# Key projections ahead of the value projections, two pairs' levels inside the latter, and one block solve on VectorE

## The chip, the cores and the metric

The kernel runs on all 8 cores of one Trainium2 chip; each core is given its own part of the sequence and runs the same program with its own data. The metric is the device time of the slowest core in microseconds (us). In a core, TensorE (PE) multiplies, VectorE (DVE), ScalarE (ACT) and GpSimd (POOL) work elementwise, and SyncE (SP) issues most transfers. Each engine goes through its own list of instructions in order; semaphores tie the lists together.

## What is computed

One decoder layer. What matters here is its RWKV-7 half: projections of the normed input, a state recurrence over time for 8 heads (4 pairs), and beside it a sliding-window attention; the output projection and a gated ConvFFN follow.

```python
h = _rmsnorm(x, P['norm_pre_mix']) * (1.0 + sc1) + sh1     # sc1, sh1, ... from silu(c) @ w_ada + b_ada
p_rwkv, q, k, v = split(h @ P['w_in'])
xm = p + (prev - p) * P['rwkv_mu']                         # each row mixed with the one before it
r, k, v, wd, ad, gd = split(xm)
def step(S, inp):                                          # scan over time, per head
    r_t, w_t, k_t, v_t, kk_t, a_t = inp
    sa = einsum('bhvk,bhk->bhv', S, -kk_t)
    S = S * w_t + sa[..., None] * (kk_t * a_t) + v_t[..., None] * k_t
    return S, einsum('bhvk,bhk->bhv', S, r_t)
```

## The kernel before

Everything is float32. The program of a core has these stages, which PE goes through in turn:

1. **Projections** (`SEQ`). Nine 128-column chunks of `w_in` are projected over all 1026 columns of the input (`step`, L567, 8 steps to a projection; a projection is P0 to P8). P0 gives the low-rank inputs. In `FULL` a key chunk and a value chunk of the same head pair alternate: P1 key 0, P2 value 0, P3 key 1, and so on. Between the steps stand, placed by `between_steps`, the other pieces of work. `ada` and `turn` (L499, L507) make a group of modulation values, of which DVE does the rest (`modulation`). `D`, `A` (L583) and `N` (L594) are the decay, rate and key-norm jobs of a pair, with work of ACT before or behind each. `V` (L589) turns the values of a pair to be spilled to HBM by POOL (`v_spill`). `lm` (L544, two units to a pair) makes the 64x64 triangular matrices of the pair's 16 chunks; DVE and ACT take the result out of PSUM (`lm_out`, `solves_out`).
2. On DVE, `shift` mixes a projected chunk with its neighbours. `prepare` (L1452 to L1466) and `keys_scaled` (L1471 to L1483) build the scaled keys of a pair and signal `prepared`. `blocks_out` (L1505 to L1510) takes the 16x16 diagonal blocks out of the pair's matrices.
3. **Inversion** of the triangular matrices. `solve` (L415, L417) inverts the 16x16 blocks, 28 small dependent instructions, on POOL, and signals `solved`. `spread` (DVE, L1520 to L1524) lays them out. Then come four *levels* on PE, each with an evacuation behind it: `y1` and `x1` (L641, 128 matmul records of 32x32 each, two passes of 64), `y2` (L645) and `w2` (L649), 64 each. A level waits for the evacuation of the one before it.
4. **The last stretch before the recurrence** (`POST`): 11 small projections (`small`, L670, two of them 260 columns wide, the others 134), reads of keys (`rbk`), rotary turns, attention (`scores`, `probs`, `pturn`, `values`), transposed keys (`keys`, L755), and, before the change, units `lm` 6 and 7, all levels of all pairs, and the last `blocks`.
5. The recurrence over 16 chunks (it begins with L830), output projection and FFN; the change doesn't touch these.

The lists of all engines are read off `SEQ` and `POST`, so an item that moves there moves on PE, ACT and DVE at once. POOL has its own loop: for each pair, wait for the values, spill them, then solve. Results of PE lie in eight PSUM banks: a projection uses three (`job_set` alternates between two sets), `lm` uses 6 and 7, `ada` bank 7.

Of the kernel before, what the change touches and what calls it, by code (L numbers as in the profile page):

```python
# [23 lines left out]
P = 128  # L24
D = 1024
# [34 lines left out]
FULL = (12, 4, 8, 5, 9, 6, 10, 7, 11)  # L60
# [40 lines left out]
def between_steps():  # L101

    then = {(0, 3): ada_items(0), (0, 4): [("turn", 0)], (0, 5): ada_items(1), (0, 6): [("turn", 1)], (1, 2): [("bias", 0)], (2, 0): [("tanh", 0)]}
    for j in range(NJ):
        k, v, g = 1 + 2 * j, 2 + 2 * j, ADA_FIRST + 2 * j
        lm = [[("lm", 2 * (j - 1) + x)] if j else [] for x in range(2)]
        then[k, 1] = ada_items(g)
        then[k, 3] = [("turn", g)]
        then[k, 4] = [("V", j - 1)] if j else []
        then[k, 6] = lm[0]  # L110
        then[v, 0] = then.get((v, 0), []) + ada_items(g + 1) + [("D", j)]
        then[v, 2] = [("turn", g + 1), ("A", j)]
        then[v, 3] = lm[1] + [("square", j)]
        then[v, 5] = ([("blocks", j - 1)] if j else []) + [("N", j)]
    return then


def schedule():

    then, seq = between_steps(), []  # L120
    for n in range(len(FULL)):
        for k in range(KD):
            seq += [("step", KD * n + k)] + ([("P", n)] if k == KD - 1 else []) + then.get((n, k), [])
        if n >= 2 and n % 2 == 0:
            seq += [("keys_scaled", n // 2 - 1)]
    return seq
# [5 lines left out]
POST = [("small", 0), ("small", 1), ("small", 2), ("V", 3), ("small", 3), ("small", 4), ("small", 5), ("lm", 6), ("lm", 7)]  # L132
POST += [("blocks", 3), ("spread", 0), ("spread", 1), ("small", 6), ("y1", 0), ("small", 7), ("y1", 1), ("x1", 0), ("small", 8), ("x1", 1)]
POST += [("small", 9), ("y2", 0), ("small", 10), ("y2", 1), ("w2", 0), ("w2", 1), ("spread", 2), ("rbk", 0), ("rbk", 1), ("y1", 2), ("rbk", 2)]
POST += [("turn", 0), ("x1", 2), ("turn", 1), ("rbk", 3), ("y2", 2), ("turn", 2), ("turn", 3), ("w2", 2), ("spread", 3), ("turn", 4)]
POST += [("y1", 3), ("keys", 0), ("keys", 1), ("x1", 3), ("scores", 0), ("y2", 3), ("keys", 2), ("keys", 3), ("w2", 3), ("scores", 1)]
# [6 lines left out]
def build_program(nc, io):  # L143
    ctx = ExitStack()
    with ctx:
# [14 lines left out]
        def s(name):  # L160
# [35 lines left out]
        (RB, F0, F1, VT, F3, E, Bx, KB0, KB1, WD, VX), TOP = place([  # L196
            ("RB", [P, W + 2], F32), ("F0", [P, W], F32), ("F1", [P, W], F32), ("VT", [P, P], F32), ("F3", [P, W], F32), ("E", [P, W], F32),
            ("Bx", [P, W], F32), ("KB0", [P, W], F32), ("KB1", [P, W], F32), ("WD", [P, W], F32),
            ("VX", [P, NC * C], F32)], T_AT)

        (AM3,), at = place([("AM3", [P, NC, 2, C], F32)], T_AT)
        assert at <= T_AT + 3 * 4128
        (UW3,), LEV_AT = place([("UW3", [P, NCH, C], F32)], T_AT + 3 * 4128 + 512)
# [12 lines left out]
        (XB, WB, YB, RTZ, RBK), at = place([(n, [P, 2, NCH, C // 2], F32) for n in ("XB", "WB", "YB")] + [  # L216
            ("RTZ", [P, NJ, 2, NO], F32), ("RBK", [P, NH, NO], F32)], LEV_AT)
# [104 lines left out]
        def inside(q):  # L322
# [4 lines left out]
            return {"D": 2 + 2 * n, "A": 2 + 2 * n, "N": 2 + 2 * n, "V": 3 + 2 * n}[kind]  # L327
# [26 lines left out]
        PAST = UNITS - 2  # L354

# [23 lines left out]
        def lm_bank(u):  # L379
            return 6 if u < PAST else 2 + 2 * (u % 2)  # L380

        def small_bank(i):
            return (6, 7, 0, 1)[i] if i < 4 else 6 + i % 2
# [6 lines left out]
        def level_bank(step, j):  # L390
            return {"y1": 0, "x1": 2, "y2": 0, "w2": 2}[step] + j % 2
# [1500 lines left out]
```

## Time and profile before

| | us |
|---|---|
| median of 3 runs | 585.23 (585.23 to 603.74) |
| the profiled execution | 581.53 |
| its span on the slowest core (core 1) | 579.7 |
| spans of the 8 cores | 571.7 to 579.7 |
| PE busy | 490.4 (85%) |
| DVE, ACT, POOL busy | 282.3, 210.1, 83.1 |
| granted PE clock, mean of core 1 | 0.929 |

Times below are counted from the start of the span on core 1. "Busy" for PE counts matmuls in flight. The granted clock is a share of full speed, and stands at 1.0 or 0.5. A wait in square brackets is idle time of the engine just before the instruction, with what ended it; "issue" is idle time that nothing in the profile explains.

### The profile page before, as it was taken

The page shows a single profiled execution, that of the slowest core. Times are in us where ns is not written, and L with a number is a line of the kernel's source. Part 1 is how long each engine was busy: PE and PEld are TensorE (multiplying, and loading weights), DVE is VectorE, ACT ScalarE, POOL GpSimd, SP SyncE. Part 2 cuts the span into 40 slices and gives each one's busy share as a digit, 9 for nine tenths or more (in the row PEclk, how much of TensorE's full clock was granted, in tenths as well). Part 3 has the DMA queues.
Part 4 walks back from the last instruction along what each step waited for, and adds up shares of the span by engine and source line. Part 5 has one row for each costly group of instructions (what it writes and reads, how often), then busy time and mean ns, then how long its engine had stood idle before and what let it go on. Part 6 is the DMA issues. An engine that isn't in the chain of part 4 may idle for free.

```text
span 579.7 us, 13044 instructions; the slowest of 8 cores (571.7 to 579.7 us)
## 1 busy us (share of the span) xinstructions
PE 490.4 (85%) x5650; PEld 389.4 (67%) x5650; DVE 282.3 (49%) x603; ACT 210.1 (36%) x431; POOL 83.1 (14%) x160
## 2 busy tenths in 40 slices
PE   0479899999999999847787677999796999999995
PEld 0135556656666656736676555777696999999995
DVE  2473513927937838792166443555423444443003
ACT  4430135435437347300313473333233344443001
POOL 2000000011932813883000000000000000000000
PEclk9979999999999999988767678999897899999998
DMA  8999181560561452520000057600089999898801
GB/s 236 320 346 312 53 278 70 183 201 21 181 218 39 147 148 52 178 102 3 7 4 3 19 93 165 226 4 3 5 200 321 317 336 289 304 297 268 313 1 38
DMA packets 39368, 91.35 MB, mean 158 GB/s; under 512 B 17728, under 2 KB 19008, under 8 KB 38672
## 3 DMA queue, kind: packets, MB, share of 16 engines
q1 hardware_dynamic: 29680, 86.00, 46.4%
q10 hardware_dynamic: 8832, 2.23, 2.3%
q0 software_dynamic: 800, 2.29, 1.1%
q8 instruction: 45, 0.74, 0.6%
q14 instruction: 11, 0.09, 0.0%
HBM read 84.19 MB, written 6.33 MB: 156 GB/s over the span
## 4 chain that ended last, share of the span: by engine, by line
PE 73%; DVE 11%; ACT 6%; issue 4%; DMA 3%; SPq 2%; ACTq 0%; DVEq 0%
PE ps L567 19%; PE ps L979 14%; PE ps L989 7%; PE ps L670 3%; DMA ada_first<-ada 3%; PE ps L499 3%; PE ps L583 3%; PE ps L840 2%; PE ps L641 2%; PE ps L928 2%; PE ps L847 2%; PE ps L879 2%; SPq L468 2%; PE ps L855 2%; DVE SAV L1687 2%
## 5 line engine op out<-in xcount | busy, mean ns | idle before, releaser
L567 PE MATMUL ps<-XS,raw 128*128 128x342 f32 x432 | 134.6, 462 | 2.4 <-ACT XS L1041 2.4
L567 PEld LDWEIGHTS ps<-XS,raw 128*128 128x128 f32 x432 | 81.6, 194 | 47.5 <-issue 10.3
L979 PE MATMUL ps<-HX,raw_late 128*128 128x132 f32 x400 | 45.5, 276 | 0.0
L979 PEld LDWEIGHTS ps<-HX,raw_late 128*128 128x128 f32 x400 | 45.2, 190 | 0.0
L415 POOL TENSOR_TENSOR dtmp<-DA 128x14 f32<-128x14 f32 (+6 forms) x56 | 35.5, 635 | 4.4
L1754 DVE SCALAR_TENSOR_TENSOR Z<-UALL,par,Z 128x132 f32<-128x132 f32 x44 | 15.7, 356 | 40.0 <-ACT Z L1269 40.0
L670 PE MATMUL ps<-XS,raw 128*128 128x134 f32 (+1 forms) x176 | 29.7, 331 | 5.9 <-issue 3.6
L670 PEld LDWEIGHTS ps<-XS,raw 128*128 128x128 f32 x176 | 26.9, 219 | 7.6 <-issue 6.3
L1268 ACT ACTIVATE UALL<-ps 128x132 f32<-128x132 f32 x44 | 12.4, 281 | 50.0 <-PE ps L979 50.0
L417 POOL TENSOR_TENSOR DA<-DA,dtmp 128x14 f32<-128x14 f32 (+6 forms) x56 | 24.0, 429 | 4.4
L989 PE MATMUL ps<-GX,raw_late 128*128 128x132 f32 x208 | 23.8, 277 | 0.8 <-ACT Z L1269 0.8
L989 PEld LDWEIGHTS ps<-GX,raw_late 128*128 128x128 f32 x208 | 23.6, 190 | 1.0 <-issue 1.0
L979 PE MATMUL ps<-HX,raw_early 128*128 128x132 f32 x176 | 22.0, 289 | 2.5 <-DVE HX L1742 2.5
L979 PEld LDWEIGHTS ps<-HX,raw_early 128*128 128x128 f32 x176 | 21.6, 203 | 2.7 <-issue 2.7
L514 PE MATMUL ps<-F,cst 128*128 128x342 f32 x6 | 3.8, 798 | 22.7 <-DVE F L1369 22.7
L1228 ACT ACTIVATE RH<-ps 128x128 f32<-128x128 f32 x32 | 8.9, 277 | 34.2 <-PE ps L840 34.2
L1680 DVE COPY SAV<-ps 64x128 f32<-64x128 f32 x32 | 9.4, 295 | 24.3 <-PE ps L879 24.3
L1494 DVE TENSOR_TENSOR AM<-ps,cst 64x512 f32<-64x512 f32 x16 | 11.0, 689 | 20.5 <-PE ps L544 20.4
L1761 DVE TENSOR_TENSOR FO<-ps,gate 128x2 f32<-128x2 f32 (+5 forms) x6 | 1.8, 336 | 38.2 <-ACT SQ L1276 38.2
L1269 ACT ACTIVATE Z<-ps,par 128x132 f32<-128x132 f32 x44 | 20.0, 456 | 0.0
L1687 DVE TENSOR_TENSOR SAV<-ps,DC 64x128 f32<-64x128 f32 x60 | 17.3, 289 | 3.7 <-PE ps L855 2.8
L641 PE MATMUL ps<-XB,UW 32*32 32x32 f32 x512 | 7.1, 226 | 13.6 <-DVE XB L1524 13.6
(302 smaller groups left out, 907.8 us busy)
## 6 DMA issues: line engine op xcount, KB each, us to landing
raw_late<-up SPq DMA_DIRECT2D x25, 512.0 KB, 8.5
raw<-w_in SPq DMA_DIRECT2D x20, 512.0 KB, 4.5
raw_own<-ada SPq DMA_DIRECT2D x19, 512.0 KB, 6.4
ada_first<-ada SPq DMA_DIRECT2D x16, 512.0 KB, 18.5
raw<-ada SPq DMA_DIRECT2D x13, 512.0 KB, 6.6
raw_late<-down SPq DMA_DIRECT2D x13, 512.0 KB, 5.0
raw_early<-up SPq DMA_DIRECT2D x11, 512.0 KB, 9.4
XS<-xT SPq DMA_DIRECT2D x4, 1026.0 KB, 11.4
```

Source lines behind the costliest of these rows:

```text
L415: link(engine.tensor_tensor(product, x[:, q + 1:BLK, q:q + 1].broadcast_to([P, rows, q]), x[:, q:q + 1, 0:q].broadcast_to([P, rows, q]), A ...
L417: ins = engine.tensor_tensor(x[:, q + 1:BLK, 0:q], x[:, q + 1:BLK, 0:q], product, ALU.add)
L499: mm = nc.tensor.matmul(ps[q, ada_bank(g), :], cTs[:, k], raw_slot(m)[:, 512 * x:512 * (x + 1)], start=(k < 4), stop=(k >= 4))
L567: mm = nc.tensor.matmul(ps[:, b + t, 0:SL], raw_slot(m)[:, k * P:(k + 1) * P], XS[:, k, SLICES[t]], start=(k == 0), stop=(k == KD - 1))
L583: mm = nc.tensor.matmul(ps[:, b + t, 0:SL], lora[:, "DA".index(kind), n * P:(n + 1) * P], WD[:, SLICES[t]], start=True, stop=True)
L641: mm = nc.tensor.matmul(out[rows, c], stationary, moving[rows, c], start=True, stop=True, tile_position=(rows.start, rows.start))
L670: mm = nc.tensor.matmul(ps[:, small_bank(i), 0:n], raw_slot(m)[:, k * P:(k + 1) * P], XS[:, k, W - n:W], start=(k == 0), stop=(k == KD - 1))
L979: mm = nc.tensor.matmul(ps[:, i % 8, 0:NF], raw_slot(m)[:, k * P:(k + 1) * P], HX[:, k], start=(k == 0), stop=(k == KD - 1))
L989: mm = nc.tensor.matmul(ps[:, n, 0:NF], raw_slot(m)[:, n * P:(n + 1) * P], GX[:, i], start=(i == 0), stop=(i == FC - 1))
L1269: nc.scalar.activation(Z[:, n % 2, side], src, ACT.Identity, bias=param("ffn_conv_b", c), scale=param("ffn_conv_w", 2 * 2 * FC + c)).then_ ...
L1687: ins = V.tensor_tensor(dst, by_pair(4 + g, h, 2), DC[h, own, c:c + 1].broadcast_to([HD, 2, HD]), ALU.mult)
L1754: link(V.scalar_tensor_tensor(z, UALL[:, c, 1:NF + 1], param("ffn_conv_w", 2 * FC + c), z, ALU.mult, ALU.add))
```

## The change

The chunks in `FULL` are put in another order (all four keys, then all four values), `between_steps` is rewritten, and `POST` loses what moved. The levels of pairs 0 and 1 and the units `lm` 6 and 7 move from `POST` into the value projections. Levels of pairs 0 and 1 use bank 6, those of pairs 2 and 3 banks 2 and 3. The block solve of pair 3 moves from POOL to DVE; POOL solves a pair before it spills that pair's values. ACT waits for `prepared` before job A and no longer before D, and buffers are placed anew. Waits follow from the new order and banks.

```diff
-FULL = (12, 4, 8, 5, 9, 6, 10, 7, 11)
+FULL = (12, 4, 5, 6, 7, 8, 9, 10, 11)
...
+    for n in range(1, len(FULL)):
+        early = n < NJ or n == NJ + 1
+        put(n, 1 if early else 5, *ada_items(n + NJ - 1))
+        put(n, 3 if early else 7, ("turn", n + NJ - 1))
     for j in range(NJ):
-        k, v, g = 1 + 2 * j, 2 + 2 * j, ADA_FIRST + 2 * j
...
+        put(j + 2, 0, ("D", j))
+        put(j + 2, 2, ("A", j))
+        put(j + 2, 3, ("square", j))
+    put(4, 1, ("lm", 0))
+    put(4, 3, ("lm", 1))
+    put(5, 3, ("blocks", 0))
+    for j in range(NJ):
+        put(j + 2, 4, ("N", j))
+    for j in range(NJ - 1):
+        put(j + 2, 6, ("keys_scaled", j))
+        put(j + 6, 3, ("V", j))
+    put(6, 1, ("lm", 2))
+    put(6, 3, ("lm", 3))
+    put(6, 4, ("blocks", 1))
+    put(6, 6, ("keys_scaled", 3))
+    for j in range(2):
+        put(7 + j, 1, ("spread", j), ("y1", j))
+        put(7 + j, 2, ("lm", 4 + 2 * j))
+        put(7 + j, 3, ("x1", j))
+        put(7 + j, 4, ("lm", 5 + 2 * j))
+        put(7 + j, 5, ("y2", j), ("blocks", j + 2))
+        put(7 + j, 6, ("w2", j))
...
+POST = [("small", 0), ("small", 1), ("small", 2), ("V", 3), ("solve", 3), ("spread", 2), ("y1", 2), ("small", 3), ("x1", 2), ("small", 4), ("y2", 2), ("small", 5)]
+POST += [("w2", 2), ("small", 6), ("spread", 3), ("y1", 3), ("small", 7), ("x1", 3), ("small", 8), ("y2", 3), ("small", 9), ("w2", 3), ("small", 10)]
...
-        def level_bank(step, j):
-            return {"y1": 0, "x1": 2, "y2": 0, "w2": 2}[step] + j % 2
+        def level_bank(j):
+            return 6 if j < 2 else j
...
                 elif small_bank(i) == 7:
                     pe.wait_ge(s("mod_ready"), ADA_GROUPS)
-                    pe.wait_ge(s("am_out"), PAST)
                 else:
-                    pe.wait_ge(s("uw_out"), PAST)
+                    pe.wait_ge(s("w2_low"), 2)
+                    pe.wait_ge(s("w2_high"), 2)
...
+                if j < NJ - 1:
+                    solve_pair(j)
+                else:
+                    pool.wait_ge(s("blocks"), NJ)
...
                 dma(vt_dram[j, T:T + C], VT[0:C], "v_spill")
-                if j < NJ - 1:
-                    solve_pair(j)
...
             for kind, n in POST:
+                if kind == "solve":
+                    solve(V, dve, link, n)
```

Three places in the lists show the move. PE, one key projection with the D, A and N jobs of its pair: before, D stood one step and a modulation group (L499) behind the end of the projection before, and three steps stood between A and N (in the later pairs a unit `lm` as well):

```order
L567 MATMUL ps<-XS,raw_85 128x342 x15
L499 MATMUL ps<-raw_85,cTs 32x512 x4
L499 MATMUL ps<-raw_own,cTs 32x512 x4
L583 MATMUL ps<-WD,lora 128x342 x3
L567 MATMUL ps<-XS,raw_85 128x342 x6
L507 MATMUL ps<-cst,ada_rows 128x128 x4
L583 MATMUL ps<-WD,lora 128x342 x3
L567 MATMUL ps<-XS,raw_85 128x342 x9
L594 MATMUL ps<-E,cst 128x342 x3
L567 MATMUL ps<-XS,raw_85 128x342 x12
```

Now (line numbers are of the changed kernel: L584 is the step, L600 D and A, L611 N, L515 `ada`) D follows one step behind the projection's end, and two steps and a `turn` (L523) stand between A and N:

```order
L584 MATMUL ps<-XS,raw_85 128x342 x12
L600 MATMUL ps<-WD,lora 128x342 x3
L584 MATMUL ps<-XS,raw_85 128x342 x3
L515 MATMUL ps<-raw_own,cTs 32x512 x2
L515 MATMUL ps<-raw_85,cTs 32x512 x4
L515 MATMUL ps<-raw_own,cTs 32x512 x2
L584 MATMUL ps<-XS,raw_85 128x342 x3
L600 MATMUL ps<-WD,lora 128x342 x3
L584 MATMUL ps<-XS,raw_85 128x342 x3
L523 MATMUL ps<-cst,ada_rows 128x128 x4
L584 MATMUL ps<-XS,raw_85 128x342 x3
L611 MATMUL ps<-E,cst 128x342 x3
```

A modulation group, one step and the third step behind A have moved away from where they stood. The second place is PE in the value projection P7 of the changed kernel, with the levels of pair 0 (L645 is y1 and x1, L649 y2, L653 w2, L561 `lm` 4 and 5, L606 V):

```order
L584 MATMUL ps<-XS,raw_85 128x342 x6
L645 MATMUL ps<-XB,UW_97 32x32 x64
L584 MATMUL ps<-XS,raw_85 128x342 x3
L561 MATMUL ps<-AM_96,BK 64x64 x32
L584 MATMUL ps<-XS,raw_85 128x342 x3
L606 MATMUL ps<-cst,VX 128x128 x8
L607 MATMUL ps<-cst,VX 64x128
L645 MATMUL ps<-YB,WB 32x32 x64
L584 MATMUL ps<-XS,raw_85 128x342 x3
L561 MATMUL ps<-AM_96,BK 64x64 x32
```

These levels stood in `POST` before, around its sixth to eleventh small projection; a step of a projection now stands between any two of them. The third place is DVE between its last work for the projections and the first `spread` of `POST`. Before:

```order
L1494 TENSOR_TENSOR AM_110<-ps,cst 64x8x64 x4
L1505 STREAM_TRANSPOSE TE<-UW_111 32x512 x4
L1508 TENSOR_SCALAR DA<-TE,cst 128x256
L1509 SCALAR_TENSOR_TENSOR DA<-TE,cst,DA 128x256
L1510 MEMSET DA 128x16
L1520 SCALAR_TENSOR_TENSOR TE<-DA,cst 128x16x16 x2
```

Now (the first rows are the shift and the modulation behind the last projection, L431 and L433 the solve of pair 3, of whose 28 instructions the first and last stand here):

```order
L1458 SCALAR_TENSOR_TENSOR VX_110<-RB_99,par_52,VX_110 128x1024
L1462 COPY Vo_68<-VX_110 128x134
L1399 TENSOR_REDUCE mod_54<-ps 128x8
L1400 TENSOR_TENSOR mod_54<-mod_54,par_52 128x8
L431 TENSOR_TENSOR dtmp_88<-DA_86 128x14
L433 TENSOR_TENSOR DA_86<-DA_86,dtmp_88 128x14
...
L431 TENSOR_TENSOR dtmp_88<-DA_86 128x14
L433 TENSOR_TENSOR DA_86<-DA_86,dtmp_88 128x14
L1539 SCALAR_TENSOR_TENSOR TE_87<-DA_86,cst_51 128x16x16 x2
```

The evacuations of the last `lm` units and the last block extraction are gone from here, and the solve stands in their place, ahead of the layout of pair 2.

## Rows read from the trace of the kernel before

**Rows 1.** Stretches, core 1: length, busy (instructions) of PE, PEld, DVE, ACT, POOL, clock, DMA

```profile
79.50:226.90 147.40, 146.03 (x961) 90.66 (x960) 90.91 (x153) 74.44 (x86) 42.27 (x69) 1.00 0.40 130
226.90:356.20 129.30, 90.67 (x2036) 79.35 (x2035) 71.11 (x138) 46.25 (x98) 36.98 (x76) 0.80 0.24 59
```

**Rows 2.** Who waited for whom, PE, 226 to 357: total, times, longest

```profile
PE ps L641 <- DVE XB L1524: 13.6, 3, 8.3
...
PE ps L641 <- issue: 4.0, 2, 2.2
PE ps L670 <- issue: 3.6, 1, 3.6
```

**Rows 3.** Chain that ended last, projections: start, length, what

```profile
119.33 3.65 PE ps L567 x12
122.99 1.85 PE ps L499 x16
...
126.77 3.45 PE ps L567 x12
...
134.11 1.09 PE ps L544 x64
```

**Rows 4.** Timeline of PE, first pair: start, length, instruction, count, [idle before, releaser]

```profile
84.12 1.97 PE L583 MATMUL ps<-WD,lora 128*128 128x342 f32 x6 [1.00 <-ACT WD L1069]
...
89.82 1.89 PE L583 MATMUL ps<-WD,lora 128*128 128x342 f32 x6
...
97.25 1.97 PE L594 MATMUL ps<-E,cst 128*128 128x342 f32 x6 [0.36 <-ACT E L1074]
```

**Rows 5.** Timeline of ACT, taking a key projection out of PSUM

```profile
122.22 1.11 ACT L1101 ACTIVATE KB<-ps,omu 128x1026 f32<-128x1026 f32 x1
```

**Rows 6.** Timeline of DVE: `prepare` begins, `keys_scaled` ends, block extraction, layout

```profile
99.33 1.23 DVE L1452 TENSOR_SCALAR F<-ps 128x1026 f32<-128x1026 f32 x1 [8.92 <-PE ps L594]
...
114.21 1.21 DVE L1483 SCALAR_TENSOR_TENSOR AM<-F,E 64x1008 f32<-64x1008 f32 x1
...
137.27 4.29 DVE L1505 STREAM_TRANSPOSE TE<-UW 32x512 f32<-32x512 f32 x4 [0.54 <-ACT UW L1048]
...
307.86 0.88 DVE L1520 SCALAR_TENSOR_TENSOR TE<-DA,cst 128x256 f32<-128x256 f32 x2
...
309.85 0.71 DVE L1524 STREAM_TRANSPOSE XB<-WB 128x512 f32<-128x512 f32 x1
```

**Rows 7.** Timeline of POOL: solve of pair 0 begins and ends; solve of pair 3 ends

```profile
142.68 1.09 POOL L1313 MEMSET UW<- 32x512 f32 x2 [24.70 <-DVE DA L1510]
...
162.99 0.22 POOL L417 TENSOR_TENSOR DA<-DA,dtmp 128x14 f32<-128x14 f32 x1
...
266.99 0.22 POOL L417 TENSOR_TENSOR DA<-DA,dtmp 128x14 f32<-128x14 f32 x1
```

**Rows 8.** Timeline of PE, last stretch: two small projections, a y1, a w2

```profile
226.79 3.82 PE L670 MATMUL ps<-XS,raw 128*128 128x134 f32 x32
...
258.41 1.93 PE L641 MATMUL ps<-XB,UW 32*32 32x32 f32 x128 [8.33 <-DVE XB L1524]
...
305.34 1.20 PE L649 MATMUL ps<-WB,YB 32*32 32x32 f32 x64 [0.19 <-ACT YB L1145]
```

**Rows 9.** Timeline of PE: second scores, first instruction of the recurrence

```profile
326.31 3.78 PE L698 MATMUL ps<-KVT,Qo 64*128 64x256 f32 x8
...
356.16 0.63 PE L830 MATMUL ps<-Eo,SAV 64*64 64x2 f32 x16 [1.60 <-DVE SAV L1668]
```

**Rows 10.** Timeline of DVE: two dependent small instructions, and a wider one

```profile
302.92 0.30 DVE L1567 TENSOR_TENSOR PR<-ps,cst 128x134 f32<-128x134 f32 x1
...
321.04 0.16 DVE L1582 TENSOR_TENSOR mx<-mx,par 128x4 f32<-128x4 f32 x1
321.23 0.16 DVE L1583 TENSOR_TENSOR sk<-par,mx 128x4 f32<-128x4 f32 x1
```

**Rows 11.** DMA issues of the span: the spill of values, KB each, us to landing

```profile
vt_dram<-VX POOLq DMA_DIRECT2D x4, 512.0 KB, 4.9
```

More of the change, by code:

```diff
@@ L103, in between_steps, with put @@
     then = {(0, 3): ada_items(0), (0, 4): [("turn", 0)], (0, 5): ada_items(1), (0, 6): [("turn", 1)], (1, 2): [("bias", 0)], (2, 0): [("tanh", 0)]}
-    for j in range(NJ):
-        k, v, g = 1 + 2 * j, 2 + 2 * j, ADA_FIRST + 2 * j
[L106 to L114, printed above, removed]
+    def put(n, k, *items):
+        then[n, k] = then.get((n, k), []) + list(items)
+    for n in range(1, len(FULL)):
+        early = n < NJ or n == NJ + 1
+        put(n, 1 if early else 5, *ada_items(n + NJ - 1))
+        put(n, 3 if early else 7, ("turn", n + NJ - 1))
+    for j in range(NJ):
+        put(j + 2, 0, ("D", j))
[20 more added lines that the diff above has]
+        put(7 + j, 6, ("w2", j))
     return then
@@ L775, in gate_rows @@
                 mm.then_inc(s("gn_gate"), 1)
+            for kind, n in SEQ:
+                if kind == "ada":
+                    ada(n)
+                elif kind == "turn":
+                    ada_turn(n)
+                elif kind == "lm":
+                    lm(n)
+                elif kind == "step":
+                    step(*divmod(n, KD))
+                elif kind == "bias":
+                    first_bias()
+                elif kind in ("y1", "x1", "y2", "w2"):
+                    level(kind, n)
+                elif kind in "DANV":
+                    job(JOB_AT[kind, n])
             for kind, n in POST:
@@ L1145, in level_low @@
                 nc.scalar.activation(dst, level_out(step, j)[rows], ACT.Copy).then_inc(s(step + "_low"), 1)
+                if step == "y2":
+                    act.wait_ge(s("w1_out"), j + 1)
+                    for rows, cols in BLOCKS:
+                        ins = nc.scalar.activation(UW[j][rows, :, cols], WB[rows, j % 2], ACT.Copy)
+                    ins.then_inc(s("diagonal"), 1)
             def exponents(u):
@@ L1525, in spread @@
                             ).then_inc(s("turned_x"), 1)
-            for kind, n in SEQ:
-                if kind == "lm":
-                    lm_out(n)
-                elif kind == "blocks":
-                    blocks_out(n)
-                elif kind == "turn":
-                    if n >= ADA_FIRST:
-                        modulation(n)
-                elif kind == "P":
-                    shift(n)
-                elif kind == "D":
-                    dve.wait_ge(s("decay_out"), n + 1)
-                    V.tensor_tensor_scan(F0[:], keep[:], F0[:], 0.0, ALU.mult, ALU.add).then_inc(s("scan"), 1)
-                elif kind == "N":
-                    prepare(n, JOB_AT["N", n])
-                elif kind == "keys_scaled":
-                    keys_scaled(n)
             def level_evacuated(step, j):
@@ L1607, in normalise @@
                 ins.then_inc(s("probs"), 1)
-            for kind, n in POST:
+            for kind, n in SEQ:
                 if kind == "lm":
@@ L1613, in _ @@
                     blocks_out(n)
+                elif kind == "spread":
+                    spread(n)
+                elif kind in ("y1", "x1", "y2", "w2"):
+                    level_evacuated(kind, n)
+                elif kind == "turn":
+                    if n >= ADA_FIRST:
+                        modulation(n)
+                elif kind == "P":
+                    shift(n)
+                elif kind == "D":
+                    dve.wait_ge(s("decay_out"), n + 1)
+                    V.tensor_tensor_scan(F0[:], keep[:], F0[:], 0.0, ALU.mult, ALU.add).then_inc(s("scan"), 1)
+                elif kind == "N":
+                    prepare(n, JOB_AT["N", n])
+                elif kind == "keys_scaled":
+                    keys_scaled(n)
+            for kind, n in POST:
+                if kind == "solve":
+                    solve(V, dve, link, n)
                 elif kind == "spread":
```

258 lines of the change are left out of this document (118 added, 140 removed).

## The prediction

> **What bounds the kernel now.** I read the stretches first. Up to 226.9 us PE is the bound: it is busy 146.0 of 147.4 us of the projections P2 to P8, at a clock of 1.00 [rows 1], so the projections are worth what PE is given to do, and any wait that is put in there is lost. From 226.9 to the first instruction of the recurrence at 356.2 [rows 9] it is another kernel: PE is busy 90.7 of 129.3 us and its clock is 0.80 [rows 1], a mean of full and half speed, so even the busy part is stretched. The waits say what ends PE's idle time there: 13.6 us are for the laid-out blocks of a pair (`spread`), the longest 8.3 us, and 7.6 us are "issue", in the middle of levels and small projections that stand thick upon each other [rows 2]. So the last stretch has room, the projections have none, and the change carries work from the one to the other. The sum has to weigh what it recovers against the waits that it makes.
>
> **Prices.** Two steps take 3.45 us (1.73 each), a modulation group 1.85, one unit `lm` 1.09 [rows 3]. A small projection takes 1.9, one of y1 and x1 1.93, one of y2 and w2 about 1.15 [rows 8]; the two small projections of 260 columns I take at 3.5, an estimate by columns from those of 134. ACT takes a projection out of PSUM by 123.3, when the projection ended at 121.1 (119.33 and one step): 2.2 us [rows 3, 5]. DVE goes from the norm job's end to `prepared` in 14.2 us: 99.3 to 115.4, less about 2 us of a shift in between [rows 6]. Block extraction takes 5.3 us (137.3 to 142.6, of which the transposes are 4.3), a layout 2.7 (307.86 to 310.56) [rows 6]. A shift with its copy takes 1.9 and a modulation 0.4, estimates from instructions of the same size as those in [rows 5] and [rows 10].
>
> **The projections: moved work.** `lm` 6 and 7 are 2.2 us, two pairs' levels 2 x (1.93 + 1.93 + 1.15 + 1.15) = 12.3: 14.5 us more on PE.
>
> **The projections: new waits.** The pieces that stood between an answer and the next question now stand elsewhere.
> - D of the first pair waits for the tanh at 84.1, for 1.00 us behind a modulation group [rows 4]. The group now comes behind it: 1.9 more.
> - D of the others stands one step (1.73) behind the projection whose bank it needs, which takes 2.2 plus a hand-over [rows 3, 5]; in P3 and P4 ACT is also still at the exponentials. 1.8 in all.
> - N needs the square, which ACT finishes 5.5 us behind A (91.7 to 97.25) [rows 4]. Before, three steps (5.2) lay in between. Now two steps and a turn (3.9) do: 1.6 each for three pairs, less 0.4 there was: 4.4.
> - Unit `lm` 1 waits for DVE to take out unit 0, and DVE stands in `keys_scaled` of pair 1, a shift and a scan first. With N of pair 1 ended at 124.0, `prepared` is at 138.2, the shift at 139.9, the scan at 142.2, the evacuation at 143.7; PE is there at 141.6. 2.2.
> - `ada` 8 waits for modulation 7, which DVE has behind `keys_scaled` of pair 2. N of pair 2 ends at 148.4, + 14.2 + 1.9 + 0.4 = 164.9; PE, with three steps, a group, a turn, two more steps and D, is there at 161.2. 3.7.
> - y1 of pair 0 needs its layout. DVE has `blocks` 1 (5.3) and `keys_scaled` of pair 3 (5.8) in one queue until 205.8, then the shift of P6, a modulation, the layout: 210.8. PE is there two steps behind the end of P6, at 205.5. POOL moves the same end: it solves pair 0 before it spills the values, and the first solve, beside a busy DVE, took 20.5 us (142.68 to 163.21) [rows 7]. The spill lands 4.9 us behind its issue [rows 11], and P6's evacuation waits for it: up to 1.7 us more. I take 5.5.
> - y1 of pair 1: shift, modulation and layout stand behind P7's evacuation, 2.2 + 1.9 + 0.4 + 2.7 = 7.2 us, PE has 3.9 to do: 3.4.
>
> Sum 22.9. The projections end 14.5 + 22.9 = 37.4 us later, at 264.3.
>
> **The last stretch.** Counted from the end of P8: the first small projection waits for w2 of pair 1, which DVE takes out behind a block extraction: start at 2.3. With two more small ones and V, PE is done at 8.9. DVE ends the shift and modulation at 4.5 and solves pair 3. No VectorE instruction of this size stands in the trace. Its nearest rows are 0.16 us for 4 columns with 0.03 between two dependent ones, and 0.30 for 134 [rows 10]; the solve has 14 to 56. Bounds: 28 x 0.19 = 5.3 and 28 x 0.33 = 9.2; I take 0.24, 6.7, as the sizes are nearer the small one. The Trainium skill ("VectorE: DVE Perf Modes", the section on the TRN2 errata) gives (N + 151)/0.96 ns for a float32 two-input operation, 5.6 us for these 28 sizes without hand-overs, and by it the sum is 1 us less. POOL's solve of pair 3 ended only at 267.2 [rows 7], 40 us into this stretch; on DVE it ends at 11.2. The layout of pair 2 ends at 13.9, so PE waits 5.1. Then run y1, small, x1, small, y2, a wide small, w2, a wide small: 16.9, to 30.9, where the layout of pair 3 is just done, and the same again with narrow ones: 13.8, to 44.7. Four reads of keys and five turns follow, then keys and scores, held by DVE's rotations: 16.5 to the end of the second scores. From there to the recurrence it took 356.2 - 330.1 = 26.1 [rows 9]; the list is the same. Sum 87.3.
>
> That is with PE at full speed and no "issue" waits. Before, these were 7.6 us [rows 2] where level followed level; now a small projection stands between any two, so I keep 1.5. Clock: the stretch ran at 0.80 [rows 1]; it is now fuller, but the rotations still leave PE idle ahead of the scores: 2.0. So 90.8 against 129.3: 38.5 us gained.
>
> **The sum.** 37.4 - 38.5 = -1.1 us on an execution of 581.5, or 580.4. The timed runs before had a median of 585.2, 3.7 above the profiled one; the same change on that gives 584.
>
> The Trainium skill ("Runtime: NRT & Kernel Launch", Instruction fetch mechanics) says of the fetching of instructions that it is hidden, since a sequencer issues more slowly than its buffer is filled. The trace has idle time of PE that no engine explains [rows 2], so I don't take it as hidden; by that rule the "issue" waits would be something else, and nothing of mine hangs on it but those 1.5 us.
>
> **The rivals.**
> - *The last stretch stays at full clock* (0.21). For it: the longest PE wait there falls from 8.3 [rows 2] to about 5. PE's 90.7 busy us at 0.80 [rows 1] are about 76 us of work at full speed, so slow clock cost up to 14. If most of that goes, also in the 26.1 us to the recurrence, and the "issue" waits with it, 9 to 12 us more are gained: 573. Against it: attention at the end is still a chain of small pieces over three engines.
> - *The waits inside the projections bring the slow clock with them* (0.14). The projections run at 1.00 [rows 1] because PE never waits long. A wait of 8.3 us before y1 [rows 2] stands in a stretch whose clock is 0.80; four new ones are 3.4 to 5.5. A step at half speed costs 1.73 more. If each wait is followed by four slow steps or so, that is 7 each for two to three waits: +14 to +20, 599, slower. It decides from the point where one such wait is enough to lower the clock. Against it: the waits of 1.0 us [rows 4] do nothing.
> - *The levels in the last stretch still outrun the supply of instructions* (0.12): the 7.6 us of "issue" [rows 2] come back in full, + 6: 590.
> - *The moved levels cost nothing where they go and DVE is in time* (0.08): if DVE's queue is shorter than I add it up, y1's waits (8.9) and `ada` 8's 3.7 shrink by half: 578.
> - The likeliest, 584, has 0.45, with 577 to 591 as its own range.
>
> **How the numbers follow.** The range leaves out the outer half of the first and the second rival: 571 to 596. The unknown solve (5.3 to 9.2) and the spill (0 to 1.7) lie within it. A measurement of this kernel can tell about 2%, 11.7 us: faster means under 573.5, slower over 597. Half of the first rival and a little of the fourth give 0.14; half of the second and a little of the third 0.10; the rest is 0.76.
>
> **What would show it.** The profile of the changed kernel should have the last projection's end at about 264 us, and the recurrence's first instruction at about 355. Each wait should stand in it: 3.7 before an `ada` group ended by DVE's modulation, 5 and 3.4 before y1 in P7 and P8, 1.6 before N, 5 before y1 of pair 2, and the solve on DVE at 0.24 per instruction. If the projections end before 255, DVE had more room than I gave it; if the clock there is under 0.97, the second rival is at work; if the "issue" waits are over 4 us in all, the third. The forecast is wrong if the projections' loss and the last stretch's gain differ by more than 10 us.

## The result and the profile after

The changed kernel is slower: 1.025 of the kernel before, with a 95% interval of 1.014 to 1.036. That is clear of no change, but not of the 2% that the prediction took as the least that can be told. It took 598.4 and 598.6 us where the kernel before took 580.7 to 585.2; its median of 604.8 us over four runs also holds two in which the cores of one die ran at a lower clock, and comparisons leave such runs out. The forecast was 584.0 us (571 to 596), and is wrong. The profiled execution took 598.56 us, 17.0 more than the 581.53 of before; its slowest core is now core 6, with a span of 596.7 us.

I cut all eight cores of both profiled executions at the same two instructions, the last product of the last projection and the first of the recurrence, and took the mean over the cores:

| us, mean of 8 cores (each instruction's start) | before | after | difference | forecast |
|---|---|---|---|---|
| last product of the projections | 225.0 | 267.4 | +42.4 | +37.4 |
| from there to the recurrence's first instruction | 129.7 | 103.4 | -26.3 | -38.5 |
| recurrence's first instruction | 354.8 | 370.8 | +16.0 | -1.1 |
| from there to the end of the span | 222.0 | 223.2 | +1.2 | 0 |

So the whole loss is there when the recurrence starts. The stretches of core 6, which answer to [rows 1]: core, window, busy us and instructions of PE, PEld, DVE, ACT and POOL, then the granted clock of PE, DMA share and GB/s.

```profile
79.50:266.90 187.40, 165.47 (x1849) 104.02 (x1849) 120.86 (x198) 84.01 (x102) 41.12 (x96) 0.95 0.30 99
266.90:367.60 100.70, 74.96 (x1142) 63.89 (x1140) 43.83 (x119) 34.15 (x80) 11.89 (x20) 0.80 0.30 74
```

The reader is to see three things: the projections no longer run at 1.00 but at 0.95; PE is idle in them for 21.9 us, where it was 1.4; and the last stretch, far shorter, still runs at 0.80.

The waits of PE in the projections of core 6 (total, times, longest), where before there were the two waits of [rows 4] and no other:

```profile
PE ps L645 <- DVE XB L1543: 9.0, 2, 5.3
PE ps L611 <- ACT E L1161: 5.0, 3, 1.7
PE ps L515 <- issue: 3.3, 1, 3.3
PE ps L600 <- ACT WD L1156: 2.9, 1, 2.9
PE ps L561 <- DVE AM L1513: 2.1, 1, 2.1
PE ps L600 <- ACT KB L1188: 1.1, 2, 0.6
```

They are y1 of pairs 0 and 1, the three N, the modulation group 8 (L515), D of the first pair (L600, 2.9), unit `lm` 1 and two other D. Together 23.4, less the 1.4 of before: 22.0, where the forecast had 22.9. The waits are thus the part that was foreseen. The one before L515 stands as "issue", but it is the one that the prediction put down to VectorE's modulation: that ends at 164.36 us and L515 starts at 164.46. What was not foreseen is what stands behind the waits. PE's timeline of core 6 at D of the first pair and around y1 of pair 0 and of pair 1:

```profile
80.85 3.50 PE L600 MATMUL ps<-WD,lora 128*128 128x342 f32 x6 [2.86 <-ACT WD L1156]
...
202.44 3.62 PE L584 MATMUL ps<-XS,raw 128*128 128x342 f32 x12
211.37 1.93 PE L645 MATMUL ps<-XB,UW 32*32 32x32 f32 x128 [5.31 <-DVE XB L1543]
213.23 3.79 PE L584 MATMUL ps<-XS,raw 128*128 128x342 f32 x6
...
218.33 1.99 PE L584 MATMUL ps<-XS,raw 128*128 128x342 f32 x6
...
243.05 1.93 PE L645 MATMUL ps<-XB,UW 32*32 32x32 f32 x128 [3.73 <-DVE XB L1543]
244.91 3.69 PE L584 MATMUL ps<-XS,raw 128*128 128x342 f32 x6
```

The two steps behind each y1 take 3.7 to 3.8 us, where the same two take 1.99 a little later, and D of the first pair takes 3.50 where it took 1.97 [rows 4]. That is half the clock behind each of the three waits. The granted clock says the same (core 6, columns as above):

```profile
211.30:217.60 6.30, 6.23 (x158) 4.30 (x162) 0.71 (x2) 0.00 (x0) 2.69 (x11) 0.50 0.01 3
```

It is not the same on every core: behind y1 of pair 0 the two steps take 3.8 us on five cores and about 2.9 on three (1, 3 and 4), and the slow D stands on five cores of eight. The granted clock of the projections is 0.95 or 0.96 on all of them, where it was 1.00 on all before.

The last stretch on core 6, among PE's waits from 196 to 370 us:

```profile
PE ps L649 <- issue: 5.7, 1, 5.7
PE ps L758 <- ACT BKT L1135: 5.6, 3, 4.0
PE ps L776 <- issue: 1.9, 1, 1.9
...
PE ps L674 <- DVE UW L1559: 1.5, 1, 1.5
```

and its timeline in the levels:

```profile
268.68 5.72 PE L674 MATMUL ps<-XS,raw 128*128 128x134 f32 x48 [1.52 <-DVE UW L1559]
...
280.67 1.93 PE L645 MATMUL ps<-XB,UW 32*32 32x32 f32 x128 [5.29 <-DVE XB L1543]
282.52 3.73 PE L674 MATMUL ps<-XS,raw 128*128 128x134 f32 x16
...
299.10 1.29 PE L645 MATMUL ps<-XB,UW 32*32 32x32 f32 x128
...
305.79 0.25 PE L649 MATMUL ps<-XB,UW 32*32 32x32 f32 x4
311.77 1.81 PE L649 MATMUL ps<-XB,UW 32*32 32x32 f32 x60 [5.74 <-issue]
313.52 3.60 PE L674 MATMUL ps<-XS,raw 128*128 128x134 f32 x16
```

y1 of pair 2 starts 14.1 us behind the end of the projections (266.6), forecast 13.9; y1 of pair 3 at +32.5, forecast +30.9. Then PE stands for 5.74 us in the middle of 64 small products, waiting for nothing that an engine does, and the next small projection takes 3.60 where it takes 2.1 at full clock. The "issue" waits between 268 and 330 us are 7.4 us in the mean of the eight cores (3.2 to 10.3). The forecast had kept 1.5.

The new solve on VectorE, its first instruction, one of the largest and its last:

```profile
271.41 0.17 DVE L431 TENSOR_TENSOR dtmp<-DA 128x14 f32<-128x14 f32 x1
...
274.47 0.22 DVE L433 TENSOR_TENSOR DA<-DA,dtmp 128x56 f32<-128x56 f32 x1
...
277.80 0.17 DVE L433 TENSOR_TENSOR DA<-DA,dtmp 128x14 f32<-128x14 f32 x1
```

277.97 - 271.41 = 6.56 us for the 28, or 0.234 each; the forecast said 0.24. The records alone add up to 5.63 us, close to the 5.6 that the prediction gives without hand-overs; the hand-overs are the other 0.9.

### What stands beside the issue wait

GpSimd's timeline of core 6 in the same microseconds (it issues the transfer `v_row<-KVT`, then has to wait for its landing):

```profile
300.14 0.62 POOL L1364 DMA_DIRECT2D v_row<-KVT  x1 [4.67 <-ACT KVT L1078]
308.65 0.55 POOL L1303 DMA_DIRECT2D VS<-cache_v  x1 [7.89 <-DMA v_row<-KVT]
```

`v_row<-KVT` writes one column of the values, 128 pieces of 4 bytes, and GpSimd waits 7.9 us for it. The DMA queues of core 6 from 303 to 312 us (packets, MB, share of 16 engines' time) hold one packet of instructions, and it is long:

```profile
q0 software_dynamic: 66, 0.07, 5.5%
q8 instruction: 1, 0.02, 4.1%
```

One packet of instructions took 4.1% of 16 x 9 us, 5.9 us. Over the whole span the same queue is

```profile
q8 instruction: 45, 0.74, 0.6%
```

or 0.6% of 16 x 596.7 us for 45, 1.3 us each. The kernel before has the same pair: its 7.6 us of "issue" [rows 2] stand between 264 and 280 us, and there the transfer runs from 267.2 to 280.2; 1.8 us of them lie ahead of it. The Trainium skill ("Runtime: NRT & Kernel Launch", Instruction fetch mechanics) says that instructions come in blocks of 16 KiB; 0.74 MB in 45 packets agrees. It also says that fetching them is mostly hidden; on core 6 PE stood idle for 5.74 us while one of them took 5.9.

Core 6 is the clearest of the eight, and the others warn against reading too much into it. Core 1 has a longer wait, and from 307.5 to 314.4 us, while PE stands and GpSimd waits for the landing, no packet of any queue is recorded on it (core 1, PE's timeline, then all its DMA):

```profile
306.85 0.25 PE L649 MATMUL ps<-XB,UW 32*32 32x32 f32 x4
314.48 1.81 PE L649 MATMUL ps<-XB,UW 32*32 32x32 f32 x60 [7.38 <-issue]
DMA packets 0, 0.00 MB, mean 0 GB/s; under 512 B 0, under 2 KB 0, under 8 KB 0
```

So the trace shows that transfer and wait stand side by side. In what way the one holds up the other it shows for core 6 only.

### The profile page after: what moved, and what is told of

Same layout as the page of the kernel before. It is cut to its first block, busy times and chain, and to the rows that moved or that the text cites. A ratio compares the mean times of both kernels' runs of the same rounds, so it can differ in the third digit from the quotient of the medians.

```text
span 596.7 us, 13052 instructions; the slowest of 8 cores (589.7 to 596.7 us)
## 1 busy us (share of the span) xinstructions
PE 498.2 (83%) x5650; PEld 390.6 (65%) x5650; DVE 286.1 (48%) x631; ACT 210.8 (35%) x431; POOL 56.9 (10%) x132
## 4 chain that ended last, share of the span: by engine, by line
PE 67%; DVE 15%; ACT 8%; issue 4%; DMA 3%; SPq 2%; ACTq 0%; DVEq 0%
PE ps L584 15%; PE ps L992 14%; PE ps L1002 7%; PE ps L674 4%; PE ps L515 3%; DMA ada_first<-ada 3%; PE ps L853 3%; PE ps L941 2%; PE ps L600 2%; PE ps L860 2%; PE ps L645 2%; PE ps L892 2%; DVE SAV L1709 2%; PE ps L868 1%; SPq L484 1%
## 5 line engine op out<-in xcount | busy, mean ns | idle before, releaser
L584 PE MATMUL ps<-XS,raw 128*128 128x342 f32 x432 | 140.1, 470 | 2.4 <-ACT XS L1054 2.4
L584 PEld LDWEIGHTS ps<-XS,raw 128*128 128x128 f32 x432 | 81.8, 196 | 48.0 <-issue 12.8
L853 PE MATMUL ps<-SAV,AM 128*64 128x64 f32 x272 | 17.5, 256 | 4.7 <-issue 2.4
L600 PE MATMUL ps<-WD,lora 128*128 128x342 f32 x48 | 17.0, 495 | 4.0 <-ACT WD L1156 2.9
L645 PE MATMUL ps<-XB,UW 32*32 32x32 f32 x512 | 7.1, 226 | 14.3 <-DVE XB L1543 14.3
L758 PE MATMUL ps<-cst,BK 128*128 128x128 f32 x68 | 13.3, 354 | 6.9 <-ACT BKT L1135 5.6
## 6 DMA issues: line engine op xcount, KB each, us to landing
XS<-xT SPq DMA_DIRECT2D x4, 1026.0 KB, 10.7
```

What stands on the lines that cost most here:

```text
L584: mm = nc.tensor.matmul(ps[:, b + t, 0:SL], raw_slot(m)[:, k * P:(k + 1) * P], XS[:, k, SLICES[t]], start=(k == 0), stop=(k == KD - 1))
L600: mm = nc.tensor.matmul(ps[:, b + t, 0:SL], lora[:, "DA".index(kind), n * P:(n + 1) * P], WD[:, SLICES[t]], start=True, stop=True)
L645: mm = nc.tensor.matmul(out[rows, c], stationary, moving[rows, c], start=True, stop=True, tile_position=(rows.start, rows.start))
L758: mm = nc.tensor.transpose(ps[:, 6 + g % 2, x * P:(x + 1) * P], BK[:, j, c].rearrange("p x t -> p (x t)"), ident)
L853: mm = nc.tensor.matmul(ps[HEADS[h], bank, at:at + HD], AM[j][:, c, h], SAV[:, j, c, HEADS[h]], start=True, stop=True)
```

## Experiments

Two questions: what the issue wait is, and what the projections lost beyond the waits. In the table, "projections" is the start of their last product and "stretch" what follows up to the recurrence, both means of eight cores in the profiled execution. The ratio is against the kernel before on the same chip, with its 95% interval; where two intervals overlap, the ratios alone don't tell two kernels apart, and the cuts by stage have to.

| run | built on | projections | stretch | profiled, us | ratio to before |
|---|---|---|---|---|---|
| before | | 225.0 | 129.7 | 581.5 | |
| changed | | 267.4 | 103.4 | 598.6 | 1.025 [1.014, 1.036] |
| e1_rowlate | changed | 267.5 | 93.7 | 587.9 | 1.015 [1.003, 1.027] |
| e2_poolsolve | changed | 268.0 | 95.3 | 597.0 | 1.018 [1.008, 1.027] |
| e3_both | changed | 267.9 | 88.2 | 583.1 | 1.002 [0.998, 1.006] |
| e4_before_rowlate | before | 224.8 | 127.4 | 579.2 | 0.998 [0.994, 1.001] |
| e5_fill | e3 | 270.9 | 89.3 | 588.9 | 1.017 [1.013, 1.020] |
| e6_post | e3 | 245.4 | 116.3 | 589.8 | 1.016 [1.011, 1.020] |
| e7_late | e3 | 259.2 | 90.8 | 577.4 | 0.994 [0.992, 0.996] |
| e8_norm | e7 | 259.7 | 90.9 | 580.0 | 0.997 [0.995, 1.000] |
| e9_fillhalf | e3 | 265.4 | 91.3 | 586.1 | 1.010 [1.006, 1.015] |
| e10_rowcopy | e3 | 269.1 | 95.9 | 594.5 | 1.016 [1.013, 1.019] |
| e11_late2 | e7 | 253.2 | 91.3 | 572.5 | 0.982 [0.979, 0.985] |

### The transfer moved behind the levels (e1, e4)

```diff
             pool.wait_ge(s("small_out"), READ_ROWS + 2)
+            pool.wait_ge(s("w2_mm"), NJ)
             nc.gpsimd.dma_start(v_row, KVT[:, 1, NK - 2:NK - 1]).then_inc(s("vrow_out"), 16)
```

> The changed kernel, with one edit: GpSimd writes the one column of values (v_row, 128 pieces of 4 bytes) and reads it back only when the last level product is done, and no longer in the middle of the last pair's levels. Theory A (the idle time of PE that stands as 'issue' before y2 of the last pair, 5.7 us on core 6 and up to 10 on others, is a fetch of instructions that took 2 to 6 us in place of 1, because it ran beside this transfer): the issue waits between 300 and 320 us go under 1 us on every core, the half clock behind them too, and the time falls by 8 to 10 us, to about 589. Theory B (levels and small projections stand too densely, so any such stretch outruns the supply; the transfer is incidental): the issue waits stay at 5 to 10 us, and the time stays within 2 us.

The issue waits between 268 and 330 us fall from 7.4 to 0.8 us in the mean (0.0 to 2.0), and the stretch from 103.4 to 93.7: 9.7 us. Core 6, the same y2 of pair 3 as above:

```profile
307.19 0.25 PE L649 MATMUL ps<-XB,UW 32*32 32x32 f32 x4
307.69 1.14 PE L649 MATMUL ps<-XB,UW 32*32 32x32 f32 x60 [0.26 <-issue]
308.76 2.10 PE L674 MATMUL ps<-XS,raw 128*128 128x134 f32 x16
```

5.74 us of idle time have become 0.26, and the small projection behind takes 2.10 again and not 3.60. The levels stand as densely as before. Theory A, but for one core of eight, which keeps 2.0 us of issue waits. The profiled execution is 10.7 us shorter; the ratio falls only from 1.025 to 1.015, with intervals that overlap.

> The kernel before, with the same edit of the v_row transfer: it is issued when the last level product is done. In its trace the 7.6 us of issue waits also stand beside this transfer (267.8 to 280.2 us). Theory A (the transfer slows the fetch): the issue waits between 262 and 285 go under 1 us and the time falls by 7 to 10 us, to about 575. Theory B (density): they stay, and so does the time.

In the kernel before, the same edit takes the issue waits of its last stretch from 8.8 to 3.0 us in the mean, and its last small projection starts 8.6 us earlier. But the recurrence starts only 2.6 us earlier, and the time, expected to fall by 7 to 10 us, is not told apart from no change. PE's waits for ACT to take out the turned keys grow, in the mean of the cores from 5.5 to 9.8 us (core 1 from 262 us on, where they were 5.3):

```profile
PE ps L755 <- ACT BKT L1186: 9.8, 2, 5.7
```

So the transfer is behind most of the issue waits there too, and most of the gain is given back by a later wait; what makes ACT late in it I did not find out. The 3.0 us that stay are not the transfer's.

### The transfer copied back into the levels (e10)

```diff
+            nc.gpsimd.dma_start(v_copy, KVT[:, 1, NK - 2:NK - 1]).then_inc(s("vcopy_out"), 16)
+            pool.wait_ge(s("vcopy_out"), 16)
             pool.wait_ge(s("w2_mm"), NJ)
             nc.gpsimd.dma_start(v_row, KVT[:, 1, NK - 2:NK - 1]).then_inc(s("vrow_out"), 16)
```

> On top of the kernel with both edits: GpSimd writes the same 128 pieces of 4 bytes once more, to a buffer that nobody reads, at the place in the middle of the levels where the changed kernel had the transfer; the real one stays behind the levels. Theory A (this transfer alone slows the fetch of instructions beside it): issue waits of 5 to 10 us come back in the levels of the last pair, with fetches of 2 to 6 us in place of 1, and the recurrence starts 7 to 10 us later, near 364 to 366. Theory B (moving it helped by what waits on its landing, GpSimd's read of the cached values): no issue wait, and the time stays.

The other direction: 128 pieces of 4 bytes that nobody reads, and the issue waits come back, from 2.0 us in e3 to 6.7 in the mean of eight cores. The recurrence starts 8.9 us later than in e3, 1.2 of them from the projections, which the edit doesn't touch. Core 0 in the middle of x1 of pair 3, and its queue of instructions from 290 to 312 us:

```profile
296.87 1.27 PE L645 MATMUL ps<-YB,WB 32*32 32x32 f32 x119
302.56 0.65 PE L645 MATMUL ps<-YB,WB 32*32 32x32 f32 x9 [4.43 <-issue]
303.14 3.89 PE L674 MATMUL ps<-XS,raw 128*128 128x134 f32 x16
```

```profile
q8 instruction: 3, 0.05, 2.8%
```

2.8% of 16 x 22 us for three packets is 3.3 us each. With e1 this shows the cause both ways: taken out of the levels, the transfer takes the issue waits with it, and put back it brings them back, though nothing waits for its data. That it acts by slowing the fetch of instructions is what the long packets on core 6 of the changed kernel and here suggest; for the cores on which PE stands longer than any packet, it is not shown.

### The solve back on GpSimd, and both edits (e2, e3)

```diff
-             ("V", 3), ("solve", 3), ("spread", 2), ("y1", 2), ...
+             ("V", 3), ("spread", 2), ("y1", 2), ...
-                if j < NJ - 1:
-                    solve_pair(j)
-                else:
...
+                solve_pair(j)
```

> The changed kernel with the block solve of the last pair back on GpSimd, everything else as it is. On VectorE it took 6.6 us ahead of the layout of pair 2, for which PE waited 5.3 us. Theory A (each wait has its own price): the solve on GpSimd takes 11.5 us from 268 and ends at 280, 15 us before it is needed; the wait before y1 of pair 2 goes from 5.3 to under 0.5 us, the half clock behind it (1.7 us) too: 6 to 7 us less. Theory B (the supply of instructions or the later issue wait decides when the stretch ends): the issue wait grows by what is gained ahead of it, and the time stays within 2 us.

The stretch shortens by 8.1 us in the mean. Core 6 of e2:

```profile
277.09 0.27 PE L607 MATMUL ps<-cst,VX 128*64 128x128 f32 x1
277.30 1.29 PE L644 MATMUL ps<-XB,UW 32*32 32x32 f32 x128
```

y1 of pair 2 follows V at once, and takes 1.29 us at full clock instead of 1.93. GpSimd's solve ends at 281.5 there, long before pair 3 wants it. The issue waits stay (6.4 us in the mean, 2.6 to 8.8), so theory B, that they grow by what is gained, is out in the mean. On the slowest core, 6, it holds in part: its issue waits grow from 5.7 to 8.8 us, its projections end later, and its recurrence starts at 367.6 us as before. The profiled execution is therefore only 1.6 us shorter, where 6 to 7 were expected.

> Both edits of the two runs before in one kernel. Theory A: they add up, 14 to 17 us less than the changed kernel, about 583, the level of the kernel before. Theory B (one stretch, one bound): no more than the better of the two alone.

The two together take 15.2 us off the stretch, of 9.7 + 8.1 alone, and the kernel is level with the one before. So the last stretch would have given all that was forecast, and 3 us more (41.5 against 38.5), had the transfer and the solve stood elsewhere. The issue waits left in it are 2.0 us, near the 1.5 of the forecast.

### Spare products in the waits (e5, e9)

```diff
+                if step == "y1" and j < 2:
...
+                    for x in range((11, 7)[j]):
+                        nc.tensor.matmul(ps[:, level_bank(j)], ident, XS[:, x % KD, 0:512], start=True, stop=True)
```

> On top of the kernel with both edits (the solve of the last pair on GpSimd, the v_row transfer behind the levels): 11 and 7 spare products of 128x512 on TensorE into a bank that is free, in the waits before y1 of pair 0 and of pair 1 (5.3 and 3.7 us). They compute nothing that is used and end before the wait does; the waits stay. Theory A (a wait of that length lowers the clock): six products of 342 columns behind each y1 take 2.0 us again and not 3.7, and the projections end 3.4 us earlier at the same waits. Theory B (the small products of the levels lower it, not the idle time): they stay at 3.7 us, and nothing is gained.

I had sized the spare work wrongly:

```profile
206.61 9.60 PE L624 MATMUL ps<-XS,cst 128*128 128x512 f32 x22
216.15 1.29 PE L652 MATMUL ps<-XB,UW 32*32 32x32 f32 x128
217.36 2.00 PE L584 MATMUL ps<-XS,raw 128*128 128x342 f32 x6
```

11 products are 22 passes, 9.60 us in a wait of 5.3. The time is lost, but the row that counts is the last: 2.00 us for the two steps, where it is 3.79 behind an idle PE.

> On top of the kernel with both edits, spare products in the waits before y1 of pairs 0 and 1 again, but 5 and 4: in the run with 11 and 7 each stood for two passes of 0.44 us, so that they ran 9.6 and 6.2 us, 4.3 and 2.4 longer than the waits. Now they take 4.4 and 3.5 us, inside the waits of 5.3 and 3.7. Theory A (the idle time lowers the clock, and the overrun of 6.7 less 3.4 us of clock made that run longer): the projections end 3.4 us earlier than with both edits alone, at about 264.5, and the time falls by 2 to 4 us. Theory B (filling costs more than the clock gives back): they end at 268 or later.

With 5 and 4 the spare work fits (core 6):

```profile
208.08 4.45 PE L624 MATMUL ps<-XS,cst 128*128 128x512 f32 x10
213.60 1.29 PE L652 MATMUL ps<-XB,UW 32*32 32x32 f32 x128 [1.06 <-DVE XB L1542]
214.81 1.99 PE L584 MATMUL ps<-XS,raw 128*128 128x342 f32 x6
```

The level product itself takes 1.29 instead of 1.93, the two steps 1.99 instead of 3.79. From the start of y1 of pair 0 to the last product of the projections it is 50.9 us in the mean, against 53.6 in e3: 2.7 us is what the fill gave back of the slow clock behind these two waits, theory A with a size a little under the 3.4 expected. The granted clock of the projections goes from 0.95 to 0.985 in the mean. The whole kernel gained nothing: the stretch behind grew by 3.1 us, with 4.5 us of issue waits there (mean) against e3's 2.0. A version to use this is not; why those waits moved stays open.

### The levels back behind the projections (e6)

```diff
-    for j in range(2):
-        put(7 + j, 1, ("spread", j), ("y1", j))
...
+POST = [("small", 0), ..., ("V", 3), ("spread", 0), ("spread", 1), ("y1", 0), ("small", 3), ("y1", 1), ("x1", 0), ...]
```

> On top of the kernel with both edits: the levels of pairs 0 and 1 go back behind the projections (two pairs side by side between the small projections, as before the change); the order of keys and values stays, and so do all eight lm units in the projections. Theory A (the levels inside the projections cost 12.3 us of products, 9.0 of waits for layouts and 3.5 of half clock, and the last stretch, no longer held by the issue waits, would take them for their products and little more): the projections end 25 us earlier, near 243, the last stretch is 14 to 18 us longer, and the time falls by 7 to 11. Theory B (the move pays for itself): the last stretch grows by 25 us or more, and the time is the same or longer.

The projections end 22.5 us earlier, near the 25 expected, but the stretch grows by 28.1: theory B. It has issue waits of 9.4 us in the mean from 245 to 330 us, now with the transfer out of the way, where level follows level of two pairs (core 0):

```profile
PE ps L639 <- issue: 6.1, 4, 3.7
PE ps L639 <- DVE XB L1532: 3.8, 2, 3.5
PE ps L643 <- issue: 2.7, 1, 2.7
```

So density does make issue waits too, in stretches thicker than the changed kernel's: here both couples of pairs stand level by level, in the kernel before only one did, and e4 keeps 3.0 us. 7.4 of the 28.1 us by which the stretch grows are these waits. Against this order, with its recurrence 5.6 us later than in e3, having two pairs' levels among the projections pays; that part of the change was sound.

### The waits in the projections taken out (e7, e8, e11)

```diff
-    put(6, 4, ("blocks", 1))
...
-    for j in range(2):
-        put(7 + j, 1, ("spread", j), ("y1", j))
...
+    put(7, 0, ("spread", 0), ("lm", 4))
+    put(8, 0, ("w2", 0), ("spread", 1))
...
+    for j in range(2):
+        put(7 + j, 2, ("y1", j), ("blocks", j + 1))
```

> On top of the kernel with both edits: the levels of pairs 0 and 1 stay in the projections P7 and P8 but run one step later, the block extractions (5.3 us of VectorE each) stand behind the layout they delayed, and GpSimd spills the values of pairs 1 and 2 before it solves. Theory A: the waits before y1 (5.3 and 3.7 us) shrink to under 2 us together and the half clock behind them (1.7 each) goes: 9 to 12 us less than with both edits. Theory B (VectorE is full in this stretch, so the wait only moves to x1, y2 or the modulation): less than 4 us.

The projections end 8.7 us earlier and nothing of it is lost to x1 or y2; 2.6 come back in the stretch, whose start now holds w2 of pair 1, so that the recurrence starts 6.1 us earlier. That lies between the two theories (9 to 12 us, and less than 4), nearer A: both waits before y1 are gone, but a new one of 2.4 us stands before unit `lm` 4. The slow clock goes with the waits: the projections' granted clock rises from 0.95 to 0.975 in the mean. That is why they end 8.7 us earlier with only 5.0 us less of waits. This kernel is slightly faster than the one before.

Then, on top of this (e8):

```diff
-        early = n < NJ or n == NJ + 1
+        early = n < NJ
-        put(j + 2, 4, ("N", j))
+        put(j + 2, 5, ("N", j))
-    put(6, 1, ("lm", 2))
-    put(6, 3, ("lm", 3))
+    put(6, 2, ("lm", 2))
+    put(6, 4, ("lm", 3))
```

> On top of the kernel before it in this list (levels one step later): the norm job of each pair goes one step later (three steps behind A, as before the change), and modulation group 8 with lm units 2 and 3 goes later in P5 and P6. Theory A: the three waits of 1.65 us before N and the one of 3.3 us before the modulation group go: 5 to 8 us less again. Theory B (preparing a pair on VectorE is what sets the pace of the key projections): a later N makes the next wait, for lm unit 1 or the next D, longer by as much, and nothing is gained.

Nothing gained. The waits before N are gone, and D waits for ACT's copies instead, three times, 6.4 us where it was 1.1 (core 0):

```profile
PE ps L603 <- ACT KB L1192: 6.4, 3, 2.3
```

That is theory B: the key projections' chain through ACT and VectorE sets their pace, and a later question moves the wait.

Last, on top of e7 and with N where e7 has it (e11):

```diff
-        early = n < NJ or n == NJ + 1
+        early = n < NJ
-    put(6, 1, ("lm", 2))
-    put(6, 3, ("lm", 3))
+    put(6, 2, ("lm", 2))
+    put(6, 4, ("lm", 3))
-    put(7, 0, ("spread", 0), ("lm", 4))
+    put(7, 0, ("spread", 0))
+    put(7, 1, ("lm", 4))
```

> On top of the kernel with the levels one step later: only modulation group 8 and lm units 2 and 3 go later in P5 and P6, and lm unit 4 one step later in P7; the norm jobs stay where they are. Theory A: the 3.3 us before group 8 and the 2.4 us before lm unit 4 go, 3 to 5 us less in the projections. Theory B (VectorE is behind there, so the wait moves to lm unit 2): less than 1.5 us.

The projections end 6.0 us earlier again, and the kernel takes 572.5 us, 0.982 of the one before: the fastest here. The waits of 3.3 and 2.4 us are gone, but for 0.7. That it gained 6.0, more than the 5.0 of waits, fits with the projections' granted clock, which rises again, to 0.99 in the mean.

## Why the prediction was wrong, step by step

- **New waits in the projections, 22.9**: measured 22.0 on core 6. D0 1.9 (1.9 said), the others 1.1 (1.8), N 5.0 less 0.4 (4.4 said), `lm` unit 1 2.1 (2.2), group 8 3.3 (3.7), y1 5.3 and 3.7 (5.5 and 3.4). Right, all but D.
- **Moved work, 14.5**: too high. I priced y1 and x1 at 1.93 from [rows 8], which was a row at half clock behind a wait of 8.3 us. At full clock it is 1.29. By 1.29, 1.29, 1.20 and 1.20 two pairs are 10.0, with `lm` 6 and 7 12.2. The two wide small projections erred the other way: 3.77 each, said 3.5 by columns, where the columns give 3.7.
- **The projections at full speed**: this failed first. The step put in waits and no clock behind them, though the second rival named it. PE's busy time in the projections rose by 165.5 - 146.0 = 19.5 us, not by 14.5; against work of 12.2 that leaves 7.3 us (by the means over the cores it is 42.4 - 22.0 - 12.2 = 8.2). The granted clock of 0.95 in place of 1.00 fits it: 0.05 of 187.4 is 9.4 us, some of which fell on idle time. e9 shows 2.7 of it to stand behind the two y1. Behind the wait of 2.86 us before D it shows on five cores, on core 6 with 3.50 in place of 1.97. Behind the one of 3.3 us it shows on three: on core 1 the ten records that follow take 2.77 us, on core 6 1.48.
- **"Before, these were 7.6 us where level followed level; now a small projection stands between any two, so I keep 1.5"**: this is the step that failed most. It knew one cause, density, and for that 1.5 was about right: with the transfer away 0.8 (e1) and 2.0 (e3) are left. The other cause, the transfer of 4-byte pieces, it left out, and this stayed in the middle of the levels. The waits measured 7.4 in the mean, and with the slow clock behind them they cost the 9.7 us of e1, of the 12.2 by which the last stretch's gain fell short (26.3 against 38.5). Of the other 2.5 us, 1.6 had come by y1 of pair 3 (32.5 against 30.9 on core 6), where a small projection took 3.73 in place of 2.10 behind the wait of 5.29. That is slow clock in the middle of the levels, where the term of 2.0 for the clock thought of the scores; no run takes it apart from the rest.
- **The solve on VectorE**: 0.234 each (0.24), its wait 5.3 (5.1). Right as a size. But I priced it only against GpSimd's end 40 us into the old stretch. Undone in the new order it is worth 8.1 us, since GpSimd has time there.
- **Everything behind**: from the second scores to the recurrence 367.6 - 340.8 = 26.8 (26.1). Right.
- **The sum**: -1.1, + 5.0 in the projections, + 12.2 in the stretch is +16.1; the recurrence starts 16.0 us later.
- **The rivals**: two of them held in part, at once. The third (issue waits come back, +6) had the right place, but its reason, density, is not the one that e1 and e10 show, and it priced no slow clock behind them. The second (slow clock inside the projections) had the right mechanism, with 7 to 8 us instead of 14 to 20, since behind a y1 two steps are slow and not four. I had priced them as if only one could happen. The first rival took 90.7 busy us at a clock of 0.80 for 76 at full speed; 0.80 of 90.7 is 72.6. Its gain didn't come, as the stretch stayed at 0.80. "Over 4 us of issue", "clock under 0.97" and a loss and a gain more than 10 us apart were all named as signs, and all three stand in the profile (7.4, 0.95, and 42.4 against 26.3).

## What to carry to other kernels

An "issue" wait on PE is to be looked up before it is put down to density: see which small transfer is on its way beside it, how long the packets of instructions took there, and whether a semaphore that PE waits for was given just then. Both causes are real here, the transfer (e1, e10) and density (e6), so move the transfer and see what stays. A wait put into a stretch at full clock costs itself plus the half-speed work behind it, so price waits of about 3 us and more with it, and take prices of moved work from rows at full clock. When a solve or the like changes engines, ask whether the engine it leaves has time in the new order, not in the old.

## What the runs showed of the hardware

- GpSimd waited 7.1 to 15.5 us for one transfer of 128 pieces of 4 bytes (both kernels, all cores). Beside it fetches of 16 KB of instructions took 2 to 6 us where they took about 1, and TensorE had issue waits of 7.4 us in the mean; without it 0.8. I had not expected a transfer of half a kilobyte to stop TensorE. How it does so stays open: on core 1 TensorE stood for 7.38 us with no packet recorded in nearly all of them.
- After a wait of 3.7 or 5.3 us TensorE ran at half clock on every core, over all or part of the level product and the two steps behind it (5.7 us on core 6). After one of 3.3 us it did so on three cores of eight, after one of 2.86 us on five. From 100 to 160 us, where the waits were 2.2 us at most, every core had 1.00.
- Levels of two pairs side by side (products of 32x32) brought issue waits of 9.4 us in the mean with the transfer away (e6).
- A float32 product of 512 columns stands as two records of 0.44 us.
